# Fused two-block transformer on one core: four expert rows summed by TensorE, the last context value chunk placed behind them, one modulation row and its load moved into the feed-forward, a square-root table loaded earlier

**Profiler page.** How to read it: one execution, slowest core, us unless ns; L and a number is a source line. 1 busy time by engine, 2 the same in 40 slices (tenths; PEclk the granted TensorE clock), 3 DMA queues, 4 the chain that set the end, 5 groups by cost and what they waited for, 6 DMA issues and landing times.

```text
span 1753.1 us, 28795 instructions
## 1 busy us (share of the span) xinstructions
PE 1636.0 (93%) x11530; PEld 1465.9 (84%) x11530; DVE 1178.0 (67%) x1985; ACT 664.0 (38%) x1265; POOL 414.6 (24%) x327
## 2 busy tenths in 40 slices
PE   5999889996799799999998989989999999999997
PEld 3977679996798799999898547879989986989997
DVE  3675548985987497688888688655456447656554
ACT  4443323332332353333112137535334532444443
POOL 0553424442444343344443310000000000000000
PEclk8999999998999999999999999989999999999999
DMA  9668699999999999999999999964375530445442
GB/s 384 241 273 359 242 425 418 402 404 422 405 387 406 421 360 422 422 420 417 421 410 412 422 361 368 346 248 192 145 288 193 193 144 7 187 190 196 178 166 91
DMA packets 58306, 542.68 MB, mean 310 GB/s; under 512 B 6464, under 2 KB 6592, under 8 KB 7744
## 3 DMA queue, kind: packets, MB, share of 16 engines
q1 hardware_dynamic: 21168, 271.37, 39.1%
q0 software_dynamic: 37008, 269.50, 37.6%
HBM read 539.80 MB, written 1.05 MB: 309 GB/s over the span
## 4 chain that ended last, share of the span: by engine, by line
PE 57%; DMA 22%; DVE 12%; issue 7%; ACT 1%; POOL 1%; SPq 0%; POOLq 0%; DVEq 0%; ACTq 0%
PE psum L485 57%; DMA arena<-in_experts,idx_stage 18%; DVE arena L2331 4%; DMA ring<-in_w_ada 2%; DMA ring<-in_w_in 1%; DVE arena L2320 1%; DMA ring<-in_w_ffn 1%; DVE ring_r L1833 1%; POOL arena L1268 1%; DVE arena_r L1899 0%; DVE small L2320 0%; ACT ring_r L1321 0%; DVE x_t L2234 0%; DVE arena L2439 0%; DVE arena L1991 0%
## 5 line engine op out<-in xcount | busy, mean ns | idle before, releaser
L2320 DVE CUSTOM_DVE_ANT_0 arena<-arena 128x1024 f32<-128x1024 f32 x256 | 313.7, 1225 | 154.4 <-DMA arena<-in_experts,idx_stage 148.4
L1833 DVE TENSOR_TENSOR ring_r<-ring,ring_r 128x1024 fp32r<-128x1024 f32 (+1 forms) x216 | 258.9, 1214 | 211.3 <-ACT ring_r L1321 209.9
L1268 POOL DMA_INDIRECT arena<-in_experts,idx_stage x256 | 304.2, 1188 | 370.2 <-DVE arena L2331 158.5
L1321 ACT ACTIVATE ring_r<-ring 128x1024 fp32r<-128x1024 f32 (+1 forms) x216 | 223.6, 1048 | 189.8 <-PE psum L485 135.6
L485 PE MATMUL psum<-small_r,ring_r 128*128 128x256 f32 x1600 | 288.5, 284 | 5.0 <-DVE h_t_r L1921 3.5
L485 PE MATMUL psum<-small,arena 128*128 128x128 f32 x2080 | 255.3, 285 | 37.0 <-ACT small L1695 36.9
L485 PEld LDWEIGHTS psum<-small,arena 128*128 128x128 f32 x2080 | 250.3, 201 | 41.5 <-ACT small L1695 35.7
L485 PEld LDWEIGHTS psum<-small_r,ring_r 128*128 128x128 f32 x1600 | 246.4, 189 | 10.5 <-issue 9.8
L485 PE MATMUL psum<-h_t,ring 128*128 128x256 f32 (+1 forms) x1360 | 247.4, 340 | 2.1 <-ACT h_t L1577 2.1
L485 PEld LDWEIGHTS psum<-h_t,ring 128*128 128x128 f32 x1360 | 218.7, 191 | 24.8 <-issue 3.9
L485 PE MATMUL psum<-arena_r,ring_r 128*128 128x256 f32 x1552 | 228.0, 282 | 2.8 <-DVE arena_r L1899 2.8
(11 more groups left out here) (263 smaller groups left out, 1710.8 us busy)
## 6 DMA issues: line engine op xcount, KB each, us to landing
ring<-in_w_ffn SPq DMA_DIRECT2D x35, 2048.0 KB, 9.7
ring<-in_w_in SPq DMA_DIRECT2D x31, 2048.0 KB, 10.6
ring<-in_w_ada SPq DMA_DIRECT2D x25, 2048.0 KB, 9.4
ring<-in_w_ffn SPq DMA_DIRECT2D x24, 1408.0 KB, 7.1
arena<-in_w_ada SPq DMA_DIRECT2D x5, 2048.0 KB, 14.4
ring<-in_w_out SPq DMA_DIRECT2D x4, 2048.0 KB, 8.6
ring<-in_peer_wq SPq DMA_DIRECT2D x4, 2048.0 KB, 13.0
ring<-in_p_ret SPq DMA_DIRECT2D x4, 2048.0 KB, 8.0
```

The lines of the kernel that those rows point to most:

```text
L1268: nc.gpsimd.indirect_dma_start(rows[slot % GBUF], None, dram["experts"], bass.IndirectOffsetOnAxis(ap=idx_stage[:, slot:slot + 1], axis=0) ...
L1321: nc.scalar.activation(upper(i), whole(i, ring), ACT.Copy).then_inc(hi_made, 1)
L1833: nc.vector.tensor_tensor(whole(i, ring_r), whole(i, ring), upper(i).bitcast(F32), ALU.subtract).then_inc(lo_made, 1)
L2320: step(nc.vector.tensor_tensor_reduce(u, u, h2[:, n // PER_TILE, :], 1.0, 0.0, ALU.mult, ALU.add, dots[:, n % 8, s:s + 1]), sem("dots"))
```

**Old kernel.**

- median of three timed runs: 1747.82 us (1746.44 to 1751.56)
- span of the profiled execution, the one time that is known of it: 1753.1 us
- busy: PE / DVE / ACT / POOL: 1636.0 / 1178.0 / 664.0 / 414.6 us
- mean of the DMA over the span: 310 GB/s
- chain that ended last: PE 57%, DMA 22%, DVE 12%, issue 7%

**Reference program.**

```python
# first block (L = 256 tokens, two tiles of 128)
x = x + gate1 * (mix(rms_norm(x) * (1 + scale1) + shift1) @ w_out)
h2 = rms_norm(x, norm2_w) * (1.0 + scale2) + shift2
# peer_ffn: each token chooses 8 heads x 16 = 128 of 16384 experts
a = gelu(einsum('bqhkd,bqd->bqhk', peer_u[expert], hb))
x = x + gate2 * einsum('bqhk,bqhkd->bqd', g * a, peer_v[expert])

# second block; mod_x and mod_c are nine rows each of silu(c) @ w_ada_2 + b_ada_2
x   = x   + 0.5 * g1x * swiglu(modulate(rmsnorm(x),   sh1x, sc1x), w13_ffn1, w2_ffn1)
ctx = ctx + 0.5 * g1c * swiglu(modulate(rmsnorm(ctx), sh1c, sc1c), w13_ffn1, w2_ffn1)
kc, vc = the key and value projections of ctx
x = x + g2x * merge(retention(x, kc, vc), fourier(x))
x = x + 0.5 * g3x * swiglu(...)
return rmsnorm(x, norm_final)
```

**Patch.** Four things are edited. DVE stops summing two batches from the end instead of one (`PE_BATCHES = 2`), so PE adds four rows, and ACT makes their four diagonals. `vc7` (now the first token tile's last quarter) leaves the context's chunks; PE runs its first four matmuls behind the four rows, then the sum of squares, then its last four, and only then is its slab released, on which slab 2 waits. Rows 22 and 23 are multiplied behind `h2` and `h6`; SP issues slab 1 right behind slab 0, row 22 behind slab 2, row 23 behind slab 4 and the late constants behind slab 5; ACT and DVE wait for the constants behind the first eleven groups. ACT runs a square root of one column ahead of the squares, copies piece 0 between the squares and piece 2 ahead of its modulated blocks.

```diff
-IN_ROWS, GATE_ROWS = {0: 23, 10: 24}, (25, 26, 27)
+IN_ROWS, GATE_ROWS = {2: 22, 6: 23, 10: 24}, (25, 26, 27)
+ROWS_AFTER = {2: GAP, 4: GAP + 1}
+LATE_AFTER = 5
+PE_BATCHES = 2
...
-CTX_FIRST, CTX_SECOND = QUERY + 5 + 4 * ALONE, 122 - 4 * ALONE
+CTX_FIRST, CTX_SECOND = QUERY + 5 + 4 * ALONE, 120 - 4 * ALONE
...
+def value_chunk(i):
+
+    c, t = divmod(i, NT)
+    return c, NT - 1 - t if i >= 6 else t
...
-                for i in range(8):
-                    c, t = divmod(i, NT)
-                    if t == 0:
+                for i in range(7):
+                    c, t = value_chunk(i)
+                    if i % NT == 0:
                         w = next_slab("w_in_2", 4 + c).rearrange("p (k n) -> p k n", k=KD)
...
+                last_values.append(w)
+
+            def last_value_half(o, half):
+
+                for k in range(4 * half, 4 * half + 4):
+                    last = mm(o[:, 0:BANK], h_t[:, k, 0:P], last_values[0][:, k, :], k == 0, k == KD - 1)
+                return last
...
-            for s in range(BATCH):
+            for s in range(PE_BATCHES * BATCH):
                 pe.wait_ge(sem("diag"), SLOTS + s + 1)
-                add_row(1, NT * SLOTS - BATCH + s, SLOTS + s, False, s == BATCH - 1)
-            squares_by_block("x1", tokens=slice(P, L))
-            gap_mod_row(22)
+                add_row(1, NT * SLOTS - PE_BATCHES * BATCH + s, SLOTS + s, False, s == PE_BATCHES * BATCH - 1)
+            o_norm, o_value = begin("ss_x1", "act"), begin("vc7", "act")
+            last_value_half(o_value, 0)
+            for k in range(KD):
+                pe.wait_ge(sem("sq_x1"), k + 1)
+                last = mm(o_norm[:, P:L], ones[:], sq2[:, k, P:L], k == 0, k == KD - 1)
+            end(last)
+            end(last_value_half(o_value, 1))
+            release()
...
-                if n == tail_at:
-                    for j in range(2):
...
+                if n - tail_at in ROWS_AFTER:
+                    m = ROWS_AFTER[n - tail_at]
...
+                if n == tail_at + LATE_AFTER:
                     sp.wait_ge(sem("experts_added"), 1)
...
+                if n >= BATCHES - PE_BATCHES:
+                    for s in range(BATCH):
+                        diagonal(BATCH * n + s, SLOTS + BATCH * (n - BATCHES + PE_BATCHES) + s)
...
-            norm_hi("x1", 1, mod2_v[:, 0, :, 0], ["yt1_0", "yt1_1"], between={KD: lambda: split_until(first_pieces + 1)},
-                    tokens=last_tile)
-            mod_row_of(22)
+            nc.scalar.activation(stat[:, 14:15], eps, ACT.Sqrt)
+            norm_hi("x1", None, None, ["yt1_0", "yt1_1"], between={4: lambda: split_until(first_pieces),
+                                                                  KD: lambda: split_until(first_pieces + 1)}, tokens=last_tile)
+            split_until(first_pieces + 2)
+            normed_hi(1, mod2_v[:, 0, :, 0], h_hi, tokens=last_tile)
+            split_until(first_pieces + PIECES - 1)
+            copy_out("vc7", vc[:, 0, 3 * BANK:4 * BANK])
+            tile_ff_act("f1")
             act.wait_ge(sem("late"), 64)
-            tile_ff_act("f1")
...
-                if PER_TILE <= n < BATCHES - 1:
+                if PER_TILE <= n < BATCHES - PE_BATCHES:
                     sum_batch(n)
...
-                if n == BATCHES - 2:
+                if n == BATCHES - PE_BATCHES - 1:
                     step(nc.vector.memset(stat[:, 0:1], 0.0), sem("experts"))
...
-            v.wait_ge(sem("late"), 64)
             tile_ff_dve("f1", half_gate["x1"], "x2")
```

More of the change, by code:

```diff
@@ L944, in first_hidden @@
                     yield
+            last_values = []
             def w13(i):
@@ L1075, in context @@
                     ctx_end(f"vc{i}", last)
-                    if t == NT - 1:
+                    if i % NT == NT - 1:
                         release()
                     yield
+                last_values.append(w)
[3 more added lines that the diff above has]
+                return last
             cycle[:] = range(BANKS - 2)
@@ L1212, in _ @@
                     sp.dma_start(early[:], dram["early"]).then_inc(sem("early_landed"), 16)
-                if n == tail_at:
-                    for j in range(2):
[L1215 to L1219, removed]
+                if n - tail_at in ROWS_AFTER:
+                    m = ROWS_AFTER[n - tail_at]
+                    if m == GAP:
+                        sp.wait_ge(sem("row_free_dve"), GBUF + SLOTS - GBUF + 2)
+                    else:
+                        sp.wait_ge(group_done, index["yt1_1"] + 1)
+                    sp.dma_start(gap_slab[m - GAP], dram["w_ada_2"][MODS[m][1]]).then_inc(gap_landed[m - GAP], 16)
+                if n == tail_at + LATE_AFTER:
                     sp.wait_ge(sem("experts_added"), 1)
@@ L1693, in diagonal @@
                 act.wait_ge(sem("weights"), g + 1)
-                act.wait_ge(sem("row_free_pe"), GBUF + turn - GBUF // 2 + 1)
+                act.wait_ge(sem("row_free_pe"), GBUF + min(turn - GBUF // 2 + 1, SLOTS - 1))
                 nc.scalar.activation(diag[:, turn % (GBUF // 2), :], ident, ACT.Identity,
@@ L1717, in last_diagonals @@
                     weigh(BATCH * n + s)
-                    diagonal(BATCH * n + s, SLOTS + s)
+                    diagonal(BATCH * n + s, SLOTS + BATCH * (PE_BATCHES - 1) + s)
             def fades():
@@ L1978, in tile_ff_dve @@
                 for i in range(8):
+                    if i == 0:
+                        v.wait_ge(sem("late"), 64)
                     if i < RH:
```

**Estimate beforehand.** PE was taken as the bound nearly everywhere outside the gap. With -6.2 us up to h1, +3.7 for rows 22 and 23, and waits of 2.9 and 3.8, 1747.82 + 4.0 gave 1751.8 us, range 1743.8 to 1755.5.

**After the run.** The edit hardly moved the run time (+0.28%).

The changed kernel took 1755.57 us as the median of 15 runs (1751.24 to 1759.28), the kernel before 1749.54 in 15 runs beside them (1746.44 to 1755.20). The ratio is 1.0028, 95% interval 1.0018 to 1.0038: slower by 4.9 us (3.2 to 6.7). The two medians lie 6.0 us apart. Forecast were 1751.8 us against 1747.8, a ratio of 1.0023. The profiled execution took 1754.16 us, its span is 1752.4.

The account below looks back on a forecast made before the run.

Parts of the forecast that it names:

- The gap: Between the expert rows and the feed-forward's second slab: h1 was to end at 1064.2 against 1070.41, -6.2 us.
- The rows' own gain: At the expert rows: PE starts 4.0 us sooner but adds two rows more for 3.6, gain 0.4 us.
- the table's place: Square root's table load of 1.28 us moves to where ACT waits; free or at double cost, the sum would not move.
- Behind `h1`: From the end of h1 to row 24: rows 22 and 23 cost +3.7 us, two waits for late slabs follow.
- The queue of loads: Loads land one behind the other, 4.87 us apart, constants 4.8; late slabs turn a 2.5 us gain into +4.0.
- The waits: PE waits 2.9 us ahead of h5 and 3.8 us ahead of h6, and nowhere behind.
- The clock: PE's granted clock was to be 1.0 from about 1036 to 1084.
- rival B: The waits also bring PE's clock down, +5.7 to +6.7 us, 1754.0 us, if h6's wait is over 3 us; chance 0.18.
- The wait ahead of the rows: PE runs dry about 1024.9, waits 7.4 us for DVE and begins the rows at 1.2 GHz.
- Rival A: The added loads stay hidden in the feed-forward, leaving only -2.5 us, 1745.3 us; chance 0.22.
- rival C: Moved chunks hold PE in the context until 1036, so it starts no sooner: +4 us on the forecast, 1755.5; chance 0.03.

Follow-up runs that it names:

- spread: The changed kernel with row 22 and the four constants issued ahead of slab 2, row 23 still behind slab 4; ratio to the kernel before 0.9992, stretch 88.2 us.
- second profile: The changed kernel, unchanged, profiled once more in a single run; 94.3 us from the end of DVE's sum of rows 250 and 251 to row 24.
- late_early: The changed kernel with only the four constants issued early, behind slab 1; ratio to the kernel before 1.0011, stretch 90.6 us.
- vc7_back: The changed kernel with the last value chunk back among the context's chunks; ratio to the kernel before 1.0016, stretch 96.7 us.

**Why the forecast held, and what in it did not.**

*The gap.* Forecast 19.5 us from the identity matmuls to the feed-forward and 12.4 from there to the end of `h1`. Measured were 19.4 and 12.5 (1058.12) in the first profile, 17.3 and 12.5 in the second. The sum took the low clock at the rows for certain, and only the first execution had it, so the match with 19.5 is partly luck. The gain does not hang on it. From the end of the sum to the end of `h1` it was 38.1 us before and is 32.2; in the two profiles with the clock up at the rows it was 35.8 and is 30.1. That is 5.9 and 5.8 us gained, where 6.2 were forecast. The rows' own gain, 0.4, is 0.3 to 0.7. That the table's place would not move the sum holds to 0.3 us.

*Behind `h1`* the sum had a loss of 3.7 us for rows 22 and 23 and 6.7 for the two waits, 10.4 together. From the end of `h1` to row 24 it took 52.4 and 54.0 us in the kernel before and takes 66.3 and 64.2 now. For the same pairs of profiles that is 13.9 and 10.2 more.

*The queue of loads.* This was the term that turned a gain of 2.5 us into a loss, and the experiments show it by moving nothing but the loads. With the clock up at the four rows, the same PE, ACT and DVE work takes 94.3 us with row 22 and the constants behind slabs 2 and 5, and 88.2 with both ahead of slab 2 (`spread`). In time these are 1.0028 and 0.9992. With row 23 multiplied sooner as well it is 86.6. Counted from slab 2's issue (1046.17), slab 3 was forecast after 17.5 us, slab 5 after 32.2 and slab 6 after 41.8; ACT starts on them after 17.7, 33.6 and 43.0. A load beside others took 4.9 to 5.5 us rather than 4.87; the constants and slab 6 together took 9.4, where 9.7 were forecast. The "DMA: Bandwidth & Descriptors" page of the Trainium skill, Specifications, gives about 358 GB/s for a core's share of HBM; here the full stretches shown ran at 413 to 429, and the sum by that figure, +10 us, did not come.

*The waits.* Forecast 2.9 and 3.8, together 6.7; measured 4.1 and 2.0 in one profile, 3.8 and 0.9 in the other. The places were right, the split was not. The first wait is longer because slab 5 came 1.4 us later after slab 2's issue than forecast. The second is shorter because `h5` itself ran slow behind the first, 7.0 and 8.1 us from its first matmul to the transposes behind it, where 5.6 is usual.

*The clock.* The forecast had the granted clock at 1.0 from about 1036 to 1084, that is up to the first wait. So it was, moved by the 6 us by which all came sooner: 1.00 from 1031.0 to 1081.7. **What failed is the start of `h6`: the sum let it run at full clock**, and left the lower clock to rival B with a chance of 0.18 and the condition that the wait ahead of `h6` be over 3 us. In the first profile that wait was 2.00 us, and the clock fell all the same. `h6` took 7.36 us, 1.6 more than the 5.80 of a group behind a wait with the clock up (1.7 forecast). In the second profile `h6` ran at 1.00. The lower clock beside `h5` cost next to nothing, since slab 6 was late anyway.

Over all profiles the lower clock is the usual thing. Nine waits ahead of a slab from `h2` on were of 1.86 us or more. Behind eight of them it fell: 4.11, 3.83, 3.72, 3.35, 3.03, 2.62, 2.00 and 1.86. Only behind the 3.51 of `late_early` it stayed up, as it did behind each one of 1.48 and less. A slow group took 1.4 to 2.8 us longer. So rival B's mechanism had more than the 0.18 for it. The time does not decide between them: the interval, 3.2 to 6.7 us, holds the forecast's +4.0 and B's +6.2. The "TensorE: Matmul & The Clock Gate" page of the Trainium skill, HAM oscillation, tells of a kernel in which every wait for the DMA brought the clock down; the traces agree in eight of these nine.

*The wait ahead of the rows* was forecast at 7.4 us with a low clock behind it. It was 6.47 with a low clock in one profile and 1.24 without in the other: the four rows took 10.8 and 8.7 us. A term of 2 us of chance, which the sum carried as if fixed.

*The size.* Forecast +4.0 us, measured +4.9 (3.2 to 6.7). Over the stretch the two profiles of the changed kernel are 3.7 to 8.6 us longer than the two of before, 6.2 in the mean. With like clocks at the rows they are 8.0 and 4.4 longer. The forecast's own stretch is 94.5 us (1032.10 to about 1126.6). The second profile meets it with 94.3, but by terms that cancel: the gap was 2.2 us shorter than forecast, since the clock was up at the rows, and behind `h1` it took 64.2 us instead of 62.4. That the stretch differs by 6.2 and the time by less has a part in what follows row 24. The forecast had the shift stay there. From row 24 to the end of the span it is 627.5 to 628.7 us in the five profiles with waits ahead of both `h5` and `h6`, and 628.8 to 631.4 in the other seven, 630.4 and 628.8 in the two of before. So the kernels that came late got some of it back, 1 to 2 us; by what is not shown.

The median came to 1755.57 where 1751.8 was forecast: 1.7 us of this is that the kernel before, too, ran slower in the longer series than in the first three runs (1749.54 against 1747.82), and 2.0 that the change itself cost 6.0 by the medians. As a time it is 0.1 us above the range's end of 1755.5; as a ratio, 1.0028 of 1747.8 is 1752.7, inside it. The sign was right, and 4.9 us is within the 5.2 that were called no change, at its edge.

*Rival A* (loads hidden) is refuted, *rival C* too: PE waited 6.47 and 1.24 us for DVE ahead of the rows.

**What to carry to other kernels.**

Moving a load off a stage that stands still into one that is bound by compute is no gain if the idle stage was where the DMA had room. Count the loads in the order in which the queue issues them, with the landing times of the trace, and compare each slab's landing with the time at which its first piece is needed: that sum gave both places of the waits ahead of time. Ask of work put into a gap which slab it keeps occupied, but do not expect much from freeing that slab alone: `vc7_back` did so, and the waits came to 4.8 us against 6.1 and 4.7. What helped was the order. Row 22 and the constants, which wait for no slab, crossed in the gap, and the multiplication of row 23 was put ahead of the slab that comes late.

Where the time scatters by more than the effect, compare a stretch between two events that both kernels have, and look at the granted clock inside it before an edit is given the credit: here it moved the stretch by 2.1 us in one and the same kernel.

**What the runs showed of the hardware that was not expected.**

The place of the loads in the queue is worth 6 us in the same program, with every engine's work unchanged and the clock up at the four rows (94.3 against 88.2 us), and 7.7 with one row's matmuls moved as well (86.6).

The lower clock is no fixed price of a wait. It came behind eight of nine waits of 1.86 to 4.11 us ahead of a slab and stayed up behind the other, of 3.51. The group behind it took 1.4 to 2.8 us longer. Where the next load is late anyway, this costs next to nothing (`h5` in 8.3 us instead of 5.6, the wait behind it 0.9 instead of 2.0).
